# Two stretches of TensorE's program, written out before, turned into hardware loops in a one-core decoder step

### What does this kernel compute?

```python
def layer(x, kv_past, conv_prev, ssm_prev, p):
    h = rmsnorm(x, p['pre_mix_norm'])
    u = h @ p['w_in']
    qkv, z, xbc, dt_raw, gate_raw = split_in(u)
...
    y, s_new = ssd_chunked(xs, dt, a, bm, cm, s0)        # 4 groups of 8 heads, chunks of 128
    y = gated_group_rmsnorm(y.reshape(b, l, D_INNER), z, p['ssd_norm'])
    b_proj = y @ p['w_ssd_out']
...
    gu = h2 @ p['w_up']                                  # 1024 x 5632
    f = (jax.nn.silu(gu[..., :D_FF]) * gu[..., D_FF:]) @ p['w_down']   # 2816 x 1024
    x = x + rmsnorm(f, p['post_ffn_norm'])
```

### What was edited?

In TensorE's program the Python loops over the first three state-space groups and over the five feed-forward rounds become `pe.Fori`, a loop that the engine runs itself: the body is in the program once, its index is in a register, and the wait values that hold `g` or `i` are computed from that register when the program runs. The fourth group is still written out. The other engines' programs are as before. The functions called in the bodies (`group`, `first_tile`, `up`, `down`) are those of the listing above.

```diff
@@ -2400,7 +2400,7 @@
             chain_sums()
             chain_rows()
             first_tile(0, (2,))
-            for g in range(SG - 1):
+            with pe.Fori(0, SG - 1) as g:
                 group(g, g + 1)
             group(SG - 1, None)
 
@@ -2696,7 +2696,7 @@
                             pe.wait_ge(g_free[c], u + 4 * i + m - 1)
                             into(gff(c, m + 1), c, (n0 + i) % SPL, 2, 512, m * P, P, uH[par], uL[par])
 
-            for i in range(5):
+            with pe.Fori(0, 5) as i:
                 up(i * 12 + (C_FF + 4), i * 24 + (U_FF + 4), C_FF + 4)
                 down(i * 12 + (C_FF + 8), i * 24 + (U_FF + 8), C_FF + 8, i * 2, 0)
                 up(i * 12 + (C_FF + 10), i * 24 + (U_FF + 16), C_FF + 10)
```

### Where does the old version spend its time?

How to read it: one execution, slowest core, us unless ns; L and a number is a source line. 1 busy time by engine, 2 the same in 40 slices (tenths; PEclk the granted TensorE clock), 3 DMA queues, 4 the chain that set the end, 5 groups by cost and what they waited for, 6 DMA issues and landing times.

```text
span 2858.4 us, 47178 instructions
## 1 busy us (share of the span) xinstructions
PE 2751.5 (96%) x18529; PEld 2623.1 (92%) x18529; DVE 1333.2 (47%) x2462; ACT 832.0 (29%) x1952; POOL 827.0 (29%) x505
## 2 busy tenths in 40 slices
PE   7999999999999999999999988989999999999997
PEld 5988997998899899999999977889999999999997
DVE  5577468648756742222323223276733333333334
ACT  5453155146226402323333322233400000000004
POOL 2342334324234333212212121122131313131322
PEclk9999999999999999999999999999999999999999
DMA  6534544343354431123232269962111111111111
GB/s 205 174 108 122 166 127 145 121 137 119 107 169 120 151 104 47 45 63 83 52 85 60 69 194 276 286 223 105 30 53 37 52 37 52 38 52 37 52 49 68
DMA packets 340250, 301.62 MB, mean 106 GB/s; under 512 B 25592, under 2 KB 308776, under 8 KB 338704
## 3 DMA queue, kind: packets, MB, share of 16 engines
q1 hardware_dynamic: 255744, 242.30, 28.0%
q10 hardware_dynamic: 84296, 56.40, 6.7%
HBM read 249.49 MB, written 102.91 MB: 123 GB/s over the span
## 4 chain that ended last, share of the span: by engine, by line
PE 86%; DVE 3%; DMA 2%; issue 2%; ACT 2%; SPq 2%; POOL 1%; ACTq 1%; DVEq 0%; POOLq 0%
PE ps L2145 23%; PE ps L2146 22%; PE ps L2147 22%; PE ps L2471 2%; PE ps L2447 2%; PE ps L2313 1%; PE ps L2309 1%; PE ps L2153 1%; PE ps L2462 1%; PE ps L2155 1%; PE ps L2154 1%; DMA kraw<-in_cache_kv_w_dram 1%; PE ps L2515 1%; PE ps L2312 1%; DVE ssds L1703 1%
## 5 line engine op out<-in xcount | busy, mean ns | idle before, releaser
L2145 PE MATMUL ps<-hH,wH 128*128 128x384 f32 (+1 forms) x1896 | 633.7, 334 | 6.3 <-ACT zs L965 5.0
L791 POOL CAST wH<-wraw 128x1024 fp32r<-128x1024 f32 (+2 forms) x186 | 197.1, 1060 | 1494.9 <-PE ps L2147 1110.7
L2147 PE MATMUL ps<-hH,wL 128*128 128x384 f32 (+1 forms) x1896 | 620.1, 327 | 0.0
L2146 PE MATMUL ps<-hL,wH 128*128 128x384 f32 (+1 forms) x1896 | 619.6, 327 | 0.0
L793 POOL TENSOR_TENSOR wL<-wraw,wH 128x1024 fp32r<-128x1024 f32 (+2 forms) x186 | 450.0, 2420 | 14.9
L2145 PEld LDWEIGHTS ps<-hH,wH 128*128 128x128 f32 x1896 | 357.5, 189 | 22.3 <-issue 19.8
L2145 PE MATMUL ps<-mH,wH 128*128 128x384 f32 (+1 forms) x1128 | 370.9, 329 | 0.0
L2146 PE MATMUL ps<-mL,wH 128*128 128x384 f32 (+1 forms) x1128 | 370.7, 329 | 0.0
L2147 PE MATMUL ps<-mH,wL 128*128 128x384 f32 (+1 forms) x1128 | 370.2, 328 | 0.0
L2146 PEld LDWEIGHTS ps<-hL,wH 128*128 128x128 f32 x1896 | 358.0, 189 | 0.0
L2147 PEld LDWEIGHTS ps<-hH,wL 128*128 128x128 f32 x1896 | 356.9, 188 | 0.0
(11 more groups left out here) (386 smaller groups left out, 5029.2 us busy)
## 6 DMA issues: line engine op xcount, KB each, us to landing
wraw<-in_w_in_dram SPq DMA_DIRECT2D x92, 512.0 KB, 4.2
wraw<-in_w_up_dram SPq DMA_DIRECT2D x44, 512.0 KB, 3.8
ssdcr<-cum_scr ACTq DMA_DIRECT2D x32, 512.0 KB, 4.9
out_dram<-in_cache_kv_w_dram SPq DMA_DIRECT2D x16, 960.0 KB, 5.5
wraw<-in_w_down_dram SPq DMA_DIRECT2D x22, 512.0 KB, 3.8
kraw<-in_cache_kv_w_dram SPq DMA_DIRECT2D x40, 256.0 KB, 8.7
vraw<-in_cache_kv_w_dram SPq DMA_DIRECT2D x40, 256.0 KB
ssds<-in_state_ssm_dram ACTq DMA_DIRECT2D x16, 512.0 KB, 4.3
```

Of the source, the lines that this page charges most:

```text
L791: pool.tensor_copy(hi, a).then_inc(w_hi, 1)
L2145: pe.matmul(dst, hi, cols(mH[:, k, :], c), start=k == 0, stop=False)
L2146: pe.matmul(dst, hi, cols(mL[:, k, :], c), start=False, stop=False)
L2147: last = pe.matmul(dst, lo, cols(mH[:, k, :], c), start=False, stop=k == kt - 1)
```

### What were the times without the change?

| | |
|---|---|
| time, median of 3 (lowest to highest) | 2858.78 us (2853.95 to 2860.14) |
| the profiled execution's own time / its span | 2860.14 us / 2858.4 us |
| TensorE matmuls busy | 2751.5 us (96%), 18529 |
| TensorE weight loads busy | 2623.1 us (92%), 18529 |
| VectorE / ScalarE / GpSimd busy | 1333.2 / 832.0 / 827.0 us |
| granted TensorE clock, mean | 0.989 |
| chain that ended last | TensorE 86% of the span |

### Did it help?

Change in run time: +0.86%.

| | before | after |
|---|---|---|
| time, median (lowest to highest) | 2859.46 us (2853.95 to 2860.44) | 2882.89 us (2875.98 to 2885.75) |
| ratio to before, 95% interval | | 1.0086 (1.0072 to 1.0099) |
| span of the profiled execution | 2858.4 us | 2888.2 us |
| TensorE busy | 2751.5 us (96%) | 2766.8 us (96%) |
| granted TensorE clock, mean | 0.989 | 0.983 |

The kernel with the loops is 23.4 us slower by the medians. Its profiled execution is longer than the timed ones, so the profile shows 29.8 us between the spans.

What follows compares the result with a forecast made beforehand. The prediction took the kernel to be bound by TensorE issuing matmuls back to back. 2858.8 us plus 21 for returns, minus 3 covered by queued matmuls, plus 3 for computed waits gave about 2880; it predicted 2879 us, 2865 to 2900.

Steps and rivals of the forecast that it cites:

- the loss would come out at TensorE: State-space and feed-forward stretches: TensorE issues matmuls back to back, so an interruption adds to the end almost whole; slower 0.86.
- the price of a return: Jump to the loop's top on TensorE: 3.5 us, taken beside VectorE's 5.3 and 6.3 us and ScalarE's 2.7 us.
- one price for all six returns: Two returns in the state-space groups, four in the feed-forward: 3.5 us for each, 21 us together.
- 3 us off in all for matmuls still queued: At the six returns: queued matmuls cover about 3 us of the 21 us.
- 3 us for the computed waits: One register operation before most waits: hidden in long tiles, 3 us added for the scan's short transposes and matmuls.
- The other side of the forecast: Feed-forward returns find code at hand, queued matmuls cover the rest: about 2861 us; same 0.10, faster 0.04.
- Length of the body: TensorE's loop bodies: far longer than VectorE's and ScalarE's, a feed-forward pass estimated at about 110 KB of code.

### Why was the prediction right in its sum and wrong in its parts?

**The main cause.** A loop adds returns, jumps from the end of its body to the top, at which TensorE's sequencer (it reads the program and issues the instructions) stops until code is fetched. TensorE has no slack where the loops were put: its matmuls are busy for 97.5% of the state-space stretch and 99.9% of the feed-forward. The kernel with both loops took 2882.9 us against 2859.5, ratio 1.0086 (1.0072 to 1.0099). Both kernels execute the same matmuls in the same order, so the start of each can be compared between the two traces: they fall behind by 14.6 us at the two returns of the state-space loop and by 4.6 us at the four of the feed-forward loop. That is 19.2 us, against 23.4 us between the medians. The traces themselves end 29.9 us apart; 6.6 us of that lie in the sampled attention, where nothing was changed and where executions differ by as much.

**Right: that the loss would come out at TensorE, and its size.** 2879 us was forecast, in 2865 to 2900. The forecast took the price of a return from those of VectorE and ScalarE, whose programs already looped in the kernel before (2.7 to 6.3 us from branch to next pass). That step held: TensorE's branches took 3.4 to 7.8 us.

**Wrong: one price for all six returns.** The forecast took 3.5 us for each and 3 us off in all for matmuls still queued, 18 us. The queued matmuls covered 2.6 to 2.8 us at every return, about 16 us over the six. The returns of the feed-forward, whose branches took 3.4 to 3.9 us, were therefore far cheaper than forecast, 1.15 us each. Those of the state-space loop, with branches of 6.4 and 7.8 us, were far dearer, 6.7 and 7.9 us. The two errors cancelled: that 18 us forecast for the returns met 19.2 measured is luck. With the state-space loop alone the kernel took 2876.0 us, 16.0 above before.

**Missed: the fetch meets data.** The trace shows the fetch as packets of code on the instruction queue. At the boundary of two state-space groups 1.4 to 2.1 MB of weights and cache rows were in flight during the branch, and its code packet started about 4 us after the branch, against 0.9 to 1.6 us in the feed-forward, with 0.4 to 0.5 MB in flight. The trace of the kernel before held the hint. VectorE's returns at the group boundary cost 5.3 and 6.3 us: 1.4 and 1.7 MB of data moved meanwhile, and a packet of the other engines' instruction queue started 3.5 and 4.4 us after the branch (the record doesn't say for which engine). ScalarE's return, in another place, cost 2.7 us, with no data moving and such a packet after 1.2 us. Two runs bear it out from both sides. With the state-space loop alone and its return moved to a spot of the group where the DMA engines were busy for 2 to 3% of the time, length of body and number of returns unchanged, the branches took 3.7 and 3.8 us, TensorE was idle for 0.73 and 0.84 us, and the kernel took 2867.2 us. With 2 MB of copies put at the end of each feed-forward round and only the feed-forward as a loop, the four branches took 7.2 to 8.1 us and the loop cost 24.7 us; the copies alone, with TensorE's code written out, cost nothing to be seen (2862.8 against 2860.6 us). The burst as cause of the high price is shown; how the code packets and the data share the DMA engines isn't.

**Missed: the clock.** At all eight returns with idle times of 3.0 to 5.4 us, in this kernel and in two of the experiments, the matmuls behind ran at 1.2 GHz: 18 and 16 of them at the two state-space returns of the kernel with both loops, 0.32 us apart in place of 0.175. That cost 2.8 and 2.5 us beyond the stop itself (6.7 us less a step of 3.95 at the stop; 7.9 less 5.35). At all seven returns with idle times of 0.7 to 1.2 us the clock stayed at 2.4 GHz. The length of the slow stretch isn't fixed by the stop: with the state-space loop alone the first stop was as long (3.84 us idle against 3.78), only 9 matmuls ran slow, and the return cost 5.5 us in place of 6.7. The Trainium skill, "TensorE: Matmul & The Clock Gate", section "Part 1: The HAM clock gate (the "warmup" mystery)", says that the array's clock goes between these two levels with how busy it has lately been; the granted clock of 0.50 behind the long stops agrees.

**Wrong, by a little: 3 us for the computed waits.** The kernel after ran 406 single and 65 fused register operations of 32 to 53 ns on TensorE's sequencer. Between the returns the matmuls gain no steady distance from those of the kernel before: plus 1.2 us in the second group, minus 0.9 in the third, both with computed waits, and nothing within the feed-forward rounds. A feed-forward loop with a body of two rounds, one return and computed waits in four of its five rounds took 2863.4 us, ratio 1.0008 (0.9995 to 1.0021). They ran in the shadow of queued matmuls. In the scan of the state-space groups this rests on the traces alone, since in the kernel that was to test it, with every pass a loop of its own, the wait values had been folded into constants.

**The other side of the forecast.** It said that the feed-forward returns might find their code still at hand. They didn't: at every return a code packet arrived before the branch ended, in a body of about 110 KB as in a longer one, and the kernel fetched 159 in place of 147. They were cheap because the queued matmuls covered most of a short branch.

**Length of the body.** It doesn't set the price: a return over 1728 matmuls took 3.5 us, as one over 864.

**Open.** The kernel with the moved return lost 5 to 12 us, and its two returns account for about 2 of them in its trace. The one with the state-space loop in its first place lost 16.0 us by the medians, and its returns account for 10.3. In both some 5 to 6 us by the medians have no place; kernels without a loop over the groups were 2.2 to 3.4 us above before too, within the noise.

### What carries over to other kernels?

Before turning written-out code of a saturated engine into a loop, price each return where it will stand: the branch's fetch less the work that is queued behind the sequencer, plus, if the stop is long, the matmuls at half clock. Put the return where the engine has long instructions queued and no burst of DMA in flight; here the place of two returns was worth 8.9 us of 16.0. Returns of other engines' loops at the same place in the profile at hand give a first price: here 5.3 and 6.3 us for VectorE's at the group boundary, against 6.4 and 7.8 us for TensorE's branches.

### What did the runs show of the hardware that was not expected?

- Queued matmuls ran on for 2.9 to 3.2 us after a branch began, and hid 2.6 to 3.0 us of it. A branch of 3.5 us cost 0.7 to 0.8 us of idle time, one of 6.4 us 3.8.
- A branch that returns ended 1.3 to 1.6 us after the last code packet in it (16384 bytes) had ended; the packet itself took 0.9 to 1.4 us. It started 0.9 to 1.6 us after the branch where at most 0.46 MB of data was carried during the branch, and 3.3 to 5.6 us after it where 1.1 to 2.1 MB was.
- The price of a return isn't fixed even at one place: at the two group boundaries it was 6.7 and 7.9 us in one kernel, 5.5 and 4.8 in another with the same loop there, with 18 and 16 slow matmuls in the one and 9 and 10 in the other.
- Not every return is dear: in the kernel before the feed-forward returns of VectorE, ScalarE, GpSimd and SyncE took 0.16 to 0.30 us from branch to next pass.
